# A two-layer encoder trunk on eight cores: attention of the first layer between the pieces of its q, k and v projection, half of the two next projections in plain float32

**Trace summary.** The page is one execution under the profiler, slowest core; times in us unless marked ns, Lnnn a source line. Parts: engine busy times, 40 slices in busy tenths (PEclk is TensorE's granted clock), DMA queues, the critical chain, the costliest instruction groups (busy, mean ns, idle before and its releaser), DMA issues.

```text
span 1608.2 us, 10468 instructions; the slowest of 8 cores (1590.5 to 1608.2 us)
## 1 busy us (share of the span) xinstructions
PE 1069.0 (66%) x3670; PEld 555.9 (35%) x3670; DVE 786.1 (49%) x1226; ACT 354.2 (22%) x669; POOL 450.0 (28%) x381
## 2 busy tenths in 40 slices
PE   4999996889747667576675765756647866723233
PEld 3678884567513223232232322322223411200000
DVE  4965547798875656533333433333332410273432
ACT  4744432677511111100000000000001320010000
POOL 1000035000334353443433434434441000133241
PEclk9999998999968788887878878888888957655555
DMA  9995463289699999999999999999999699999998
GB/s 284 304 339 186 180 186 118 89 268 337 228 322 340 339 335 337 334 339 337 335 341 338 337 340 336 340 336 336 332 318 342 229 339 346 334 341 336 342 339 281
DMA packets 69075, 487.29 MB, mean 303 GB/s; under 512 B 8288, under 2 KB 8432, under 8 KB 10528
## 3 DMA queue, kind: packets, MB, share of 16 engines
q0 software_dynamic: 48960, 345.79, 63.9%
q1 hardware_dynamic: 20064, 140.85, 25.8%
HBM read 485.56 MB, written 1.05 MB: 303 GB/s over the span
## 4 chain that ended last, share of the span: by engine, by line
DMA 44%; PE 32%; issue 9%; DVE 8%; ACT 3%; POOL 2%; SPq 1%; DVEq 0%; POOLq 0%; ACTq 0%
DMA raw<-in_u,idx 34%; PE ps L1085 13%; PE ps L401 5%; PE ps L403 5%; PE ps L402 5%; DMA raw<-in_qkv 3%; DMA raw<-in_v,idx 3%; DVE wlo L346 3%; POOL raw L1020 2%; PE ps L802 2%; DMA raw<-in_bq 1%; DMA raw<-in_pq 1%; DMA raw<-in_o 1%; DVE raw L1036 1%; ACT diag L1060 1%
## 5 line engine op out<-in xcount | busy, mean ns | idle before, releaser
L1085 PE MATMUL ps<-raw,diag 128*128 128x512 f32 (+1 forms) x1280 | 580.0, 742 | 425.4 <-ACT diag L1060 361.9
L1036 DVE CUSTOM_DVE_ANT_0 raw<-raw,xg 128x2048 f32<-128x2048 f32 x160 | 366.6, 2291 | 516.8 <-DMA raw<-in_u,idx 516.8
L1085 PEld LDWEIGHTS ps<-raw,diag 128*128 128x128 f32 (+1 forms) x1280 | 225.3, 203 | 777.9 <-issue 391.6
L1020 POOL DMA_INDIRECT raw<-in_v,idx x160 | 225.3, 1408 | 502.6 <-PE ps L1085 469.7
L346 DVE TENSOR_TENSOR wlo<-raw,whi 128x1024 fp32r<-128x1024 f32 x168 | 221.3, 1329 | 110.1 <-ACT whi L339 109.6
L1020 POOL DMA_INDIRECT raw<-in_u,idx x160 | 178.4, 1115 | 291.5 <-DVE idx L991 217.5
L339 ACT ACTIVATE whi<-raw 128x1024 fp32r<-128x1024 f32 x168 | 176.8, 1057 | 161.6 <-PE ps L403 148.8
L401 PE MATMUL ps<-whi,hT 128*128 128x512 f32 x464 | 191.3, 412 | 31.5 <-DVE wlo L346 29.2
L402 PE MATMUL ps<-wlo,hT 128*128 128x512 f32 x464 | 184.8, 398 | 0.0
L403 PE MATMUL ps<-whi,hT 128*128 128x512 f32 x464 | 184.7, 398 | 0.0
L1060 ACT ACTIVATE diag<-ident,w 128x128 f32<-128x128 f32 x128 | 41.1, 390 | 355.3 <-DVE w L1029 349.6
(11 more groups left out here) (201 smaller groups left out, 568.7 us busy)
## 6 DMA issues: line engine op xcount, KB each, us to landing
raw<-in_qkv SPq DMA_DIRECT2D x48, 1024.0 KB, 19.7
raw<-in_o SPq DMA_DIRECT2D x32, 1024.0 KB, 8.7
raw<-in_pq SPq DMA_DIRECT2D x32, 1024.0 KB, 18.3
raw<-in_bq SPq DMA_DIRECT2D x16, 1024.0 KB, 11.2
raw<-bias_rows POOLq DMA_DIRECT2D x32, 128.0 KB, 3.3
raw<-in_kv SPq DMA_DIRECT2D x4, 1024.0 KB, 11.2
raw<-in_u,idx POOLq DMA_INDIRECT x160, 19.0
raw<-in_v,idx POOLq DMA_INDIRECT x160, 19.2
```

The source lines that it names most:

```text
L1020: g.indirect_dma_start(raw[:, unit % RING, :], None, d[kind + str(layer)], bass.IndirectOffsetOnAxis(ap=peers[layer]["idx"][:, k:k + 1], a ...
L1036: nc.vector.tensor_tensor_reduce(out=rows, in0=rows, in1=xg[:, :], scale=1.0, scalar=0.0, op0=ALU.mult, op1=ALU.add, accum_out=b["ua"][:, ...
L1085: last = nc.tensor.matmul(to, peers[layer]["diag"][:, k % G, 0:width], raw[:, unit % RING, q * NB:(q + 1) * NB], start=(k == 0), stop=(k = ...
```

**Old kernel.**

| | us |
|---|---|
| median of 3 runs before | 1620.11 (1618.58 to 1622.28) |
| the profiled execution, its own time | 1610.11 |
| its span, slowest of 8 cores (core 1) | 1608.2 |
| spans of the other cores | 1590.5 to 1606.3 |
| TensorE matmul busy | 1069.0 (66%) |
| VectorE busy | 786.1 (49%) |
| ScalarE busy | 354.2 (22%) |
| GpSimd busy | 450.0 (28%) |
| moved by DMA | 487.29 MB, 303 GB/s over the span |

**Computes.**

```python
# SEQ 256, D 2048, float32; layer 0: mixer A and PEER, layer 1: mixer B and PEER
q, k, v = split(rms_norm(h, a_norm) @ w_qkv)          # 16 heads x 2 maps x 64; v 16 x 128
q = rms_norm(q) * g / 8;  k = rms_norm(k) * g
s = q @ k.T + rel_bias;  s = where(chunk of key <= chunk of query, s, -inf)   # chunks of 64
p = softmax(s);  a = p[:, 0] - lam * p[:, 1]          # the two maps of a head
o = rms_norm(a @ v, subln) * (1 - lam_init)
h = h + o @ w_o
def peer(h, w_query, sub_keys, u, v):                 # after each mixer, h = h + peer(rms_norm(h), ...)
    q = h @ w_query                                   # 8 heads x 2 halves x 128
    scores against 2 x 128 sub-keys; top 16 of each half; top 16 of the 256 sums
    g = softmax(those 16);  experts = their indices in 128 x 128
    a = gelu(u[experts] . h);  return sum(g * a * v[experts])   # 128 experts a token, rows of 2048
# then one shared k and v (kv_w) for layer 1: 32 heads in 4 groups over a window of 128, with sinks
```

**Change tried.**

- `QKV` gives a new order of the twelve groups: q0 k0 q1 k1 v0 q2 k2 v1 q3 k3 v2 v3. The weights are laid out on the host in that order.
- Attention has no stage any more. Pieces are counted as slots (0 to 95 in qkv, 96 to 127 in o0), and lists say at which slot each head's steps stand in each queue: `SCORES` for the scores, then by fixed distances bias and minimum, exps, combination, turn and copy; `WEIGHS` for the product with v, then scaling, squares and the norm of four heads. q, k, v and the heads' buffers hold four or eight heads in place of sixteen.
- The two maps' scores of a head go to halves of one bank, one slot apart; PSUM banks 4 to 7 are shared by transposes and attention.
- The bias tiles have a buffer of their own with two places and leave the ring; GpSimd loads and masks tiles 0 and 1 early, 2 and 3 as places come free.
- The pieces of o0 go by quarters of k: all four groups on the first quarter (heads 0 to 3), then on the next. Its four groups use four banks at once.
- `PLAIN`: the first two quarters of k in o0 and in pq0 are not split. The operand is kept in float32 (`oT`, which lies in `g_row`, and `xT`) and TensorE takes one plain float32 matmul a slice from `raw`. A unit of such pieces is freed by `consumed`.
- The far tokens are loaded behind unit 0 in place of unit 3.

```diff
+QKV = (("q", 0), ("k", 0), ("q", 1), ("k", 1), ("v", 0), ("q", 2), ("k", 2), ("v", 1), ("q", 3), ("k", 3), ("v", 2), ("v", 3))
+PLAIN = {"qkv": (), "o0": (0, 1), "pq0": (0, 1), "kv": ()}
...
+O0_SLOT = len(QKV) * PIECES
+U3_SLOT = O0_SLOT + 3 * PIECES
+SCORES = (28, 32, 36, 40, 44, 49, 54, 59, 68, 73, 78, 83, 92, 95, 98, 101)
+WEIGHS = (44, 46, 48, 51, 68, 70, 72, 74, 92, 94, 96, 98, 103, 106, 109, 112)
+SECOND, LEAST, EXPS, COMBINE, TURN, COPY = 1, 4, 5, 6, 7, 10
+OUT, SQUARE = 3, 4
+SUBLN_MEAN, SUBLN_ROOT, SUBLN_SCALE = 5, 6, 7
+O0_TURNS = (60, 83, 106, 120)
+O0_COPIES = (63, 86, 109, 121)
...
+                if plain(name, x):
+                    if x % 2 == 0:
+                        wait_landed(pe, RING_AT[name, n // 2])
+                    rows = piece_raw(name, n)
+                    for y in range(PIECE // NB):
+                        k = x * (PIECE // NB) + y
+                        last = nc.tensor.matmul(ps[:, bank, :], plain_of(k), rows[:, y * NB:(y + 1) * NB],
+                                                start=(k == 0), stop=(k == KC - 1))
+                    last.then_inc(consumed, 1)
+                    continue
...
+        def attend_pe(pe, slot):
+            n = at(SCORES, slot - TURN)
+            if n is not None:
+                turn(pe, n)
+            n = at(WEIGHS, slot)
+            if n is not None:
+                weigh(pe, n)
+            n = at(SCORES, slot)
+            if n is not None:
+                scores(pe, n, 0)
+            n = at(SCORES, slot - SECOND)
+            if n is not None:
+                scores(pe, n, 1)
+            c = at(O0_TURNS, slot)
+            if c is not None:
+                turn_pe(pe, S_O0, c, xg)
...
-                if unit == RING // 2:
+                if unit == 1:
                     sp.dma_start(xf[:, :], d["x_far"]).then_inc(far_in, 16)
...
+            def bias_load(q):
+                if q == 0:
+                    g.wait_ge(turned, QUARTERS * S_O0)
+                    g.wait_ge(sq_ready, QUARTERS * (N_FAR + 1))
+                if q >= 2:
+                    g.wait_ge(own_bias, q - 1)
...
+            bias_load(0)
+            bias_load(1)
+            bias_mask(0)
+            bias_mask(1)
+            for q in range(2, KVH):
+                bias_load(q)
+                bias_mask(q)
+            g.wait_ge(consumed, PIECE0["o0"] + 2 * PIECES)
+            g.dma_start(g_row[:, :], d["g_ffn0"].to_broadcast([P, D])).then_inc(g_in, 16)
...
+            def query_beside(n, g, x):
+                behind_o0(n + 4)
...
+                if g >= 1 and x == 3:
+                    take_group(v, "pq0", g - 1, query_take(v))
                 n = STEPS_PER_PIECE * ((g - FIRST_GROUP) * PIECES + x - 1)
                 for step in range(max(n, 0), min(n + STEPS_PER_PIECE, IDX_STEPS)):
                     select_step(v, 0, 0, step, mark, marked)
```

More of the change, by code:

```diff
@@ L126 @@
 _ring_experts(1)
+SPLIT_NO, SPLIT_USED = {}, []
+for _name, _ in WEIGHTS:
+    for _n, (_, _x) in enumerate(pieces_order(_name)):
+        if not plain(_name, _x):
+            SPLIT_NO[_name, _n] = len(SPLIT_USED)
+            SPLIT_USED.append(PIECE0[_name] + _n + 1)
 def by_queue(name):
@@ L135 @@
 for _unit, (_name, _) in enumerate(RING_ORDER):
[L136 removed]
+    _at = _unit % RING, by_queue(_name)
     _seen[_at] = _seen.get(_at, 0) + 1
@@ L355, in start_lo, with started @@
                 split_lo(v, name, n)
[L357 to L377, removed]
+        def started(name, n):
+            return name in ("qkv", "kv") and n < SPLITS
@@ new lines, in build, with scores @@
+        SCORE_BANK, PROB_BANK, WEIGH_BANK = 6, 7, 4
+        def scores(pe, n, m):
+            t, j = n // 4, n % 4
+            if m == 0 and j == 0:
+                pe.wait_ge(qk_out, 2 * t + 2)
+            if m == 0 and n >= 1:
+                pe.wait_ge(s_min, n)
+            if m == 1:
+                pe.wait_ge(first_scored, n + 1)
+            dims = slice(m * HD, (m + 1) * HD)
+            nc.tensor.matmul(ps[:, SCORE_BANK, m * T:(m + 1) * T], qT[dims, t % 2, j, :], kT[dims, j, :],
+                             start=True, stop=True).then_inc((first_scored, scored)[m], 1)
@@ new lines, in own_biases @@
+        def own_biases(kvh):
+            for g in range(GROUP // 2):
+                out = ps[g * OWN:(g + 1) * OWN, PROB_BANK, T:2 * T].rearrange("p (m t) -> p m t", m=2)
+                last = nc.tensor.matmul(out, pick[:, 0:OWN], bias(kvh)[:, 2 * g:2 * g + 2, P:T], start=True, stop=True)
+            last.then_inc(own_bias, 1)
+        def attend_pe(pe, slot):
[14 more added lines that the diff above has]
+                turn_pe(pe, S_O0, c, xg)
@@ new lines, in least @@
+        def least(v, n):
+            if n == 0:
+                v.wait_ge(brow_stored, 16)
+            if n % 4 == 0:
+                v.wait_ge(bias_ready, n // 4 + 1)
+            v.wait_ge(scored, n + 1)
+            if n >= 2:
+                v.wait_ge(p_turned, n - 1)
+            for m in range(2):
+                last = nc.vector.tensor_tensor_reduce(
+                    out=s_sb[:, n % 2, m, :], in0=ps[:, SCORE_BANK, m * T:(m + 1) * T], in1=bias(n // 4)[:, 2 * (n % 4) + m, :], scale=-1.0,
+                    scalar=-LOWEST, op0=ALU.add, op1=ALU.min, accum_out=nmx[:, n % 3, m:m + 1])
+            last.then_inc(s_min, 1)
@@ L1477, in residual_beside @@
[L1477 to L1486 removed]
+                    nc.tensor.matmul(ps[0:MAPS, PROB_BANK, 0:RELS], rel[:, :], buckets[:, :], start=True, stop=True).then_inc(rel_done, 1)
```

727 lines of the change are left out of this document (377 added, 350 removed).

**After the run.** The kernel now needs 1.3% less time.

The changed kernel takes 1606.95 us (median) beside 1621.2 us for the kernel before on the same chip. The ratio is 0.9866 [0.9819, 0.9914], about 22 us less. Two more chips gave 0.9935 [0.9911, 0.9959] and 0.9921 [0.9906, 0.9935], 11 and 13 us less. Forecast were 18 us (0.989) and a time of 1602.

A forecast was written before the change was run, and what follows sets the result against it. The first expert index was taken to start the memory-bound gather stream; TensorE terms of 381.7 us from 23.2 put it at 404.9 instead of 422.5. 18 us off the 1620.1 median gave 1602, range 1584 to 1621.

The forecast's parts named there:

- insertions: Work between TensorE's projection pieces: attention 30.7 us, transposes and small products 10.7, switching streams 2.
- o0 and plain rows: Output projection, half its slices plain at 0.86 us, half split at 0.70: 49.9 us against 44.8.
- fourth rival: Plain float32 rows run at half clock, 64 slices take 55 us more: 1657 us; chance 2%.
- Waits: TensorE time not hidden up to the first index: q0 3.7, q1 4, q2 and q3 4, masks 10, end 5.4.
- q1: Second query group: VectorE has 15.4 us of work against 11.2 + 0.4 of matmuls; 4 us charged.
- q2 and q3: Last query groups: VectorE and TensorE queues level with two heads a group; 2 us charged each, 4 together.
- End: Turning o0's last operand quarter 2.4 us, first turns for the query product 1; with switching 2, 5.4 together.
- Masks: Bias-tile masks on GpSimd during k1, k2 and q3 or k3: uncovered 5, 1.5 and 3.5, together 10 us.
- Attention on TensorE: Woven heads: maps 0.86 us a head, 1.78 with weighing and turn; 16 heads plus own biases, 30.7 us.
- Order of groups: Projection: with query groups spread among k and v, only q0 waits for weights, 3.7 us against 15.8 before.
- First rival: ScalarE's queue sets the pace as table loads and exps lengthen the chain of splits: 1635 us; chance 9%.
- Second rival: All of it hides: masks, lumps and turns unfelt, a head's scores stay at 0.80 us: 1580 us; chance 14%.

The follow-up runs named there:

- more_tables: Changed kernel plus one extra ScalarE root behind each woven head's exponentials, written to a new buffer `extra`; ratio 0.9953 to the kernel before (changed kernel there 0.9921).
- early_bias: Changed kernel with the product that makes the bias rows, and their store, half a group earlier; ratio 0.9885 to the kernel before (changed kernel there 0.9921).
- late_gather: Changed kernel with GpSimd's first gather held until the first query projection's last transposed scores; ratio 0.9979 to the kernel before (changed kernel there 0.9935).
- best: Changed kernel with early_bias's edit and all of the first query projection in split float32; ratio 0.9895 to the kernel before.
- same2: The changed kernel unchanged, rerun as reference on the third chip, against the kernel before; ratio 0.9921.

**Why the prediction was right, and where it wasn't.**

The index at 404.6 against 404.9 forecast is luck: slices are 4.5 us and waits 12.7 us under the forecast, insertions 16.1 over it. And 5 us of the gain come from where the buffers lie, which no step of the prediction is about.

- *First rows, then the sum.* Slices of q, k and v: 224.0 forecast at 0.70 each. In the changed kernel an undisturbed slice takes 0.686 on average, so 219.5: 4.5 us better. more_tables, where 64 bytes more stand ahead of `hT`, has 0.700 again.
- *o0 and plain rows.* Eight rows in 3.53 us (300.24 to 303.77), 0.44 each, against 0.43; clock 1.00. A slice is 0.88, so o0 needs 32 x 0.686 + 32 x 0.88 = 50.1 where 49.9 was forecast. The step holds, plain costs more than split, and the fourth rival is out.
- *Waits.* 25.1 forecast (27.1 less 2 for switching streams), 12.4 measured. q0: 1.5 in place of 3.7, but the whole group takes 17.0 (23.77 to 40.74), 4.2 more than its slices (11.0) and four groups of transposes (1.8); 1.9 of that are its first nine matmuls, which start 0.43 apart in place of 0.23 in both kernels. q1: 2.8 in place of 4; the group took 15.4, forecast about 16. q2 and q3: nothing in place of 4. End: 3.4 in place of 3.4. Masks: 4.7 in place of 10, and that one isn't the cost I reckoned. I had each mask's time count beyond its cover; what comes through is the *start* of a late chain of row store and tile load, and early_bias shows that the masks themselves are free when they come singly. "Masks cannot be free" was wrong: a subtract held for 5.6 us is 4.4 late, and TensorE has split pieces of 2.8 us in stock. Masks next to each other are another matter, as the kernel before shows. The wait of 4.7 has its own clock price: 0.50 from 108.2 to 112.0, some 2.1 us more up to 113.2.
- *Attention on TensorE.* The step that failed most: "0.43 a map and 0.86 a head; bounds 0.80 and 1.0". It is 0.83 a map, 1.66 a head, +12.8 us for 16. That the maps can't run beside each other was foreseen. What failed is the price of one alone: "256 columns are half of the 0.43 us that a row of 512 takes". An instruction of 256 columns is followed by the next after 0.32, not 0.22, and each map takes 0.20 from its neighbours, where the forecast had 2 us for all 64 insertions. Weighing 0.45 (forecast 0.55), the turn 0.23 (0.37), four transposes 0.44 (0.35), own biases 0.70 (0.57). All insertions together are what is left of 380.8 after slices, waits and the 39.3 forecast for the query product: 380.8 - 219.5 - 50.1 - 12.4 - 39.3 = 59.5, against 30.7 + 10.7 + 2 = 43.4. Of these 16.1 us the maps are 12.8, less 3.8 for weighing and turns, plus 2.8 for transposes and own biases, less the 2 for switching that these prices contain: 9.8. The two stretches at 0.43 a matmul are 1.9 and 2.1, a second product with the sub-keys 0.8; 1.5 I can't assign. The range for the index had room for the sum but not for this term.
- *Order of groups.* Before, TensorE waited in every query group; after, in q0 and q1 only. Holds.
- *Index to time.* "Whatever brings the first index forward by x brings the end forward by x" is off by 3 us here, and late_gather refutes it as a rule. The index leads VectorE's first dot by 13.9 us in the changed kernel and by 10.8 before. The last query group's plain slices stand between: in best, which splits them, it is 10.7. A gather held back by 16.8 us cost 7.
- *First rival.* Its margin held. The Trainium skill, in "ScalarE: Activation LUTs", section "Table sets: the hidden batching unit", would batch exps and roots and prices a switch at about 2.7 us. Here a load takes 1.283 us and the next activation starts 1.30 after it did, and 14 more of them with 16 roots leave no mark in TensorE's waits (8.2 and 7.8 us without the bias tile's). In this kernel the price is ScalarE's alone, as long as ScalarE has room; no run here shows that batching would gain.
- *Second rival.* Right in that masks, q2 and q3 hide, wrong on the maps.

And what gained, up to the index? On core 1 TensorE is idle for 35.8 of the 399.3 us before (and 1.1 us between its windows) and for 12.7 of the 380.8 after (the windows above): 23.1 less. The masks' wait is 10.1 of it (14.8 less 4.7), the old attention stage 8.8 (41.6 - 32.8), the query groups 2.1 (6.4 less 4.3), o0 and the query product some 2. Against it TensorE's own instructions take 4.6 us more, from start to start. In this are the plain rows, 32 x 0.18 = 5.8 in o0 and some 3.5 in the query product, the slower maps, and on the other side the faster slices with 5. So weaving paid as a place in which masks, loads and attention's idle time hide, not as TensorE time.

**What to carry to other kernels.**

Find the instruction that starts the stream for good, not the first that feeds it: hold back each candidate by a known time and see which moves the end. When work is moved into another engine's stream, price it as it runs there: two products that shared the array cost twice when one must follow the other. And of a large stage that disappears, ask first for its single long wait; here four masks in a row were worth three quarters of the change up to the dot, and starting a load half a group earlier was worth 6 us more. Last, compare the undisturbed cost of the commonest instruction before you credit a change or charge an experiment with a difference: a buffer of 64 bytes was worth 5 us here, and looked like the cost of table loads.

**What was not expected of the hardware.**

A split slice takes 0.700 us in the kernel before (on two chips, and also without masks), and 0.686 in the four profiles of changed kernels in which I took the mean (on three chips), at the same granted clock of 1.00, with the same three instructions. In rows: 200.10, 200.33, 200.57, 200.80 before, 0.233 apart, and 45.61, 45.83, 46.06, 46.29 after, 0.227 apart. It is 5 us of the gain. more_tables is a changed kernel, on the chip of same2, and has 0.700; up to its first extra root it differs from same2 only in that buffers lie elsewhere. The change itself makes `rden`, declared ahead of `hT` too, 32 bytes longer. So it is a matter of placement; which buffer and which address decide is open.

A matmul of 64 partitions by 256 columns in plain float32 is followed by the next after 0.32 us, where one with 128 partitions and 512 columns takes 0.44: three quarters of the time for half of the columns. Why is open.

A long wait of TensorE costs more than its length. Behind 14.8 us of it the granted clock is 0.50 for some 5 us, behind 4.7 us for some 4, and matmuls start 0.43 apart in place of 0.23: 2.5 and 2.1 us more. Behind a wait of 2.0 us (350.07) the clock stays at 1.00.

DMAs issued by GpSimd amid the weights land late: 16.1 us for the bias rows (issued in 0.64) and some 13 for a tile, 1 MB in eight pieces, after its last issue; half a group earlier it is 15.8 and 11.9 (early_bias). In the kernel before the pieces of the tiles landed within 2.6 to 4.0 us of their issue (222 to 244 us, where the DMA share was 0.64 and 0.78), in the changed one within 7.3 to 26.0 (81 to 90 us, share 1.00). That the weights are what they stand behind is likely by this, and not tested.
